# Eight modulation blocks in buffers of their own, two of them summed on VectorE, and attention values taken with 128 columns as weights

## What was changed

The first eight modulation blocks get buffers of their own: four lie over `h_hi` and `h_lo`, which are not yet written, four behind the first inputs. They are queued ahead of all other weights but `lat_q`, in groups. Blocks 4 and 5 are multiplied and summed over the 8 row tiles on VectorE, and their partition sums are taken by TensorE with a column of ones. The work on the context (its load, transposes, squares, norm) moves behind `lat_q`. In the first attention the weights of the values' matmuls are the 128 columns of two neighbouring heads; one half of the 128 output rows is the wanted head, the other half is not read. A PSUM bank now holds one head (4 items) and is evicted as 64 rows, twice as often. The partition sums of the ten later blocks move from item 27 to behind the attention.

```diff
+    ada_acc = r("ada_acc", [P, 2, 2, 256])
+    ada_w03 = r.over("ada_w03", [P, 4, UNIT], h_at)
+    ada_w47 = r("ada_w47", [P, 4, UNIT])
...
+            load(0)
+            for a in (0, 1, 4, 2):
+                load_ada(a)
+            sp.wait_ge(sem["ada_pairs_even"], 32)
+            for a in (3, 5):
+                load_ada(a)
+            sp.wait_ge(sem["ada_pairs_odd"], 32)
+            for a in (6, 7):
+                load_ada(a)
+            for u in range(1, first["merge1"] + 2):
                 load(u)
...
+            def ada_columns(a):
+                dve.wait_ge(sem[ADA_PAIR[a][0]], ADA_PAIR[a][1])
+                dve.wait_ge(sem["c_silu"], 2)
+                for k in range(KT):
+                    for i in range(2):
+                        dst, w = ada_acc[:, a - 4, i, :], ada_buffer(a)[:, k * 256:(k + 1) * 256]
+                        if k == 0:
+                            ins = V.tensor_scalar(dst, w, silu_c[:, k, i:i + 1], None, ALU.mult)
+                        else:
+                            ins = V.scalar_tensor_tensor(dst, w, silu_c[:, k, i:i + 1], dst, ALU.mult, ALU.add)
...
+            def ada_sums(a):
+                pe.wait_ge(sem["ada_by_vector"], a - 3)
+                bank_, at_ = ADA_AT[a]
+                for j in range(2):
+                    for i in range(2):
+                        ins = T.matmul(ps[:, bank_, at_ + 2 * j + i:at_ + 2 * j + i + 1], ada_acc[:, a - 4, i, j * P:(j + 1) * P],
+                                       con("ones")[:, 0:1], start=True, stop=True)
...
+            norm_sum(N_X)
+            ada_turn(0)
+            ada_mm(2)
+            ada_turn(1)
+            ada_mm(3)
+            ada_turn(2)
+            ada_mm(6)
+            ada_turn(3)
+            ada_sums(4)
+            spread(N_X)
+            ada_mm(7)
+            ada_sums(5)
+            ada_turn(6)
+            ada_turn(7)
...
+            wide_gemm(first["lat_q"], h_hi, h_lo, ready=after(sem["n_lo"], 0))
             pe.wait_ge(sem["c_in_done"], 16)
+            pe.wait_ge(sem["n_t"], KT)
             for k in range(KT):
-                if k < 4:
-                    pe.wait_ge(sem["xt_done"], 5 + k)
-                else:
+                if k >= 4:
                     pe.wait_ge(sem["ctx_t"], k - 3)
                 for tt in range(2):
                     ins = turn(ps[:, 4 + k % 4, tt * P:(tt + 1) * P], c_in[:, tt, k * P:(k + 1) * P])
...
+            for k in range(5):
+                piece(first["f0"], k)
+            pe.wait_ge(sem["ctx_t"], KT)
+            norm_sum(N_CTX, 2)
+            for k in range(5, KT):
+                piece(first["f0"], k)
+            spread(N_CTX, 2)
...
             u, v = first["lat_q"], first["lat_kv"]
             for j in range(2):
                 store_tile(u, j, lat_q[:, j, :])
             next_hi()
+            for k in range(KT):
+                act.wait_ge(sem["ctx_tr"], k + 1)
+                nc.scalar.activation(cT[:, k, :], ps[:, 4 + k % 4, 0:C], ACT.Copy).then_inc(sem["ctx_t"], 1)
...
-            return n // 8, n % 8 == 7
-        return 4 + (n - 32) // 4, n % 4 == 3
+        return n // 4, n % 4 == 3
...
-                            ins = T.matmul(ps[(h % 2) * 64:(h % 2 + 1) * 64, out_bank(n), tok],
-                                           v[:, kt, (h % 8) * 64:(h % 8 + 1) * 64], pT[:, n % 2, kt * P:(kt + 1) * P],
+                            ins = T.matmul(ps[:, out_bank(n), tok], v[:, kt, h // 2 * P:(h // 2 + 1) * P], pT[:, n % 2, kt * P:(kt + 1) * P],
                                            start=kt == 0, stop=kt == nk - 1)
...
-                    if kind == "one" and n == ADA_ITEM:
-                        modulation(0)
...
             attention("one", between=last_turns)
+            modulation(0)
             modulation(1)
```

More of the change, by code:

```diff
@@ L110, in build @@
     xT = fixed("xT", [P, KT, S])
+    h_at = at[0]
     h_hi = fixed("h_hi", [P, KT, S], F32R)
@@ L172, in build @@
     w_qb = r("w_qb", [P, 2, H1 * QK1])
+    w_kvb = r("w_kvb", [P, 1024])
     r = Region(60 * 1024)
@@ L313, in build, with block_of @@
     GATED = [(kind, j) for kind in ("sig", "proj") for j in range(4)]
-    def block(w, r0, kt, c0, cols):
+    def block_of(w, r0, kt, c0, cols):
         return w[r0:r0 + kt * P, c0:c0 + cols].rearrange("(k p) c -> p k c", p=P)
@@ L323, in wide @@
     def wide(phase, kind, w, r0, c0, tiles=2, split=True):
-        add(phase, kind, [(block(w, r0, KT, c0, 256), 0, KT, 256)], tiles, split)
+        add(phase, kind, [(block_of(w, r0, KT, c0, 256), 0, KT, 256)], tiles, split)
     ADA_BLOCK = [4, 5, 6, 7, 0, 1, 2, 3]
[L328 to L331, removed]
+    ADA_VECTOR = [4, 5]
+    ADA_PAIR = {0: ("ada_pairs_even", 32), 1: ("ada_pairs_even", 32), 4: ("ada_pairs_odd", 32), 2: ("ada_pairs_odd", 32),
+                3: ("ada_pairs_even", 64), 5: ("ada_pairs_even", 64), 6: ("ada_pairs_odd", 64), 7: ("ada_pairs_odd", 64)}
+    ADA_AT = {0: (2, 0), 1: (2, 4), 2: (2, 8), 3: (2, 12), 4: (3, 0), 5: (3, 4), 6: (5, 0), 7: (7, 0)}
+    ADA_TENSOR = [a for a in range(8) if a not in ADA_VECTOR]
+    wide("lat_q", "q", t["w_in"], 0, FOUR_W, 2)
     wide("f0", "f", t["w_in"], 0, 0)
@@ L347, in build @@
             continue
-        add("merge1", "wfa", [(block(t["w_fourier"], 0, 4, 256 * j, 256), 0, 4, 256),
-                              (block(t["w_mla_o"], 0, 4, 256 * j, 256), 1024, 4, 256)], 4)
+        add("merge1", "wfa", [(block_of(t["w_fourier"], 0, 4, 256 * j, 256), 0, 4, 256),
+                              (block_of(t["w_mla_o"], 0, 4, 256 * j, 256), 1024, 4, 256)], 4)
     for j in range(4):
@@ L356, in build @@
             wide("mlp", "down", t["w_down"], D * c, 256 * j)
-    add("ab", "ab", [(block(t["w_in_2"], 0, KT, COL_AB, P), 0, KT, P)], 1)
+    add("ab", "ab", [(block_of(t["w_in_2"], 0, KT, COL_AB, P), 0, KT, P)], 1)
     for p in range(4):
@@ L386, in build, with ada_buffer @@
     for j in range(11):
-        add("down2", "down2", [(block(t["w_down_2"], 256 * j, 2, 0, D), 0, 2, D)], 0)
+        add("down2", "down2", [(block_of(t["w_down_2"], 256 * j, 2, 0, D), 0, 2, D)], 0)
     NU = len(units)
     ada_units = [u for u in range(NU) if units[u].kind == "ada"]
+    def ada_buffer(a):
+        return ada_w03[:, a, :] if a < 4 else ada_w47[:, a - 4, :]
     BY_VECTOR = [12, 13, 14, 15]
@@ L568, in wait_raw_slot @@
                         sp.wait_ge(sem["w_lo_half"], lo_half_count(u - 2))
[L569 to L572, removed]
+                elif ada_units.index(u - 2) in BY_POOL:
+                    sp.wait_ge(sem["ada_by_pool"], BY_POOL.index(ada_units.index(u - 2)) + 1)
                 else:
-                    sp.wait_ge(sem["ada_by_vector"], BY_VECTOR.index(ada_units.index(u - 2) - 8) + 1)
+                    sp.wait_ge(sem["ada_by_vector"], BY_VECTOR.index(ada_units.index(u - 2)) + 3)
             def load(u, loop=None, src=None):
@@ L587, in _, with load_ada @@
             sp.dma_start(vec_in[0:VEC_N - VEC_SPLIT, 1, :], t["vec"][VEC_SPLIT:, :]).then_inc(sem["in_done"], 16)
-            for u in range(first["merge1"] + 2):
+            def load_ada(a):
+                sp.dma_start(ada_buffer(a).rearrange("p (k c) -> p k c", c=256),
+                             block_of(t["ada_w"], 0, KT, 256 * ADA_BLOCK[a], 256)).then_inc(sem[ADA_PAIR[a][0]], 16)
+            load(0)
[8 more added lines that the diff above has]
+            for u in range(1, first["merge1"] + 2):
                 load(u)
@@ L674, in modulate @@
             def modulate(a):
-                u, chain = ada_units[8 + a], 3 * BY_POOL.index(a)
+                u, chain = ada_units[a], 3 * BY_POOL.index(a)
                 pool.wait_ge(w_in_slot[u % 2], load_count[u])
@@ L802, in _ @@
                 squares(N_X, k, xT[:, k, :])
-            for k in range(KT):
-                act.wait_ge(sem["ctx_tr"], k + 1)
-                nc.scalar.activation(cT[:, k, :], ps[:, 4 + k % 4, 0:C], ACT.Copy).then_inc(sem["ctx_t"], 1)
             def ada_rows(a):
-                act.wait_ge(sem["ada_mm"], a + 1)
-                if a >= 2:
-                    act.wait_ge(sem["ada_tr"], a - 1)
+                i = ADA_TENSOR.index(a)
+                act.wait_ge(sem["ada_mm"], i + 1)
+                if i >= 2:
+                    act.wait_ge(sem["ada_tr"], ADA_TENSOR[i - 2] + 1)
@@ L829, in _ @@
-            act.wait_ge(sem["ada_mod"], 8)
-            norm_hi(N_X, h_hi, lambda k: mod[:, k, 0:1], range(6, KT))
-            next_hi()
+            ada_rows(0)
+            ada_rows(1)
+            act.wait_ge(sem["one_eps_done"], 1)
+            std_of(N_X, 1.0 / D)
+            act.dma_start(c_in[:, :, :], t["ctx"].rearrange("(a p) c -> p a c", p=P)).then_inc(sem["c_in_done"], 16)
+            ada_rows(2)
+            ada_rows(3)
+            ada_rows(6)
+            act.dma_start(bc[:, :], t["bc"]).then_inc(sem["bc_rope_done"], 16)
@@ new lines, in _ @@
```

(73 more changed lines are left out.)

100 lines of the change are left out of this document (38 added, 62 removed).

## The computation

```python
mod_x = jax.nn.silu(c) @ ada_w[l] + ada_b[l]
sh1, sc1, g1, sh2, sc2, g2 = jnp.split(mod_x[:, None, :], 6, axis=-1)
mod_c = jax.nn.silu(c_ctx) @ ada_w[l] + ada_b[l]
csh1, csc1, cg1, csh2, csc2, cg2 = jnp.split(mod_c, 6, axis=-1)
hc = modulate(rmsnorm(ctx, norm1_g[l]), csh1, csc1)      # 256 context tokens
kc, vc = mla_kv(kvlc, krc, kv_norm_g[l], w_kvb[l], k_gain[l], None)
hx = modulate(rmsnorm(x, norm1_g[l]), sh1, sc1)          # 512 tokens
px = hx @ w_in[l]                                        # 1024 -> D_IN
kx, vx = mla_kv(...); qx = mla_q(...)                    # 8 heads, 64 value columns each
att_x = latent_attention(qx, [kx, kc], [vx, vc])         # softmax(q k^T) v over 768 keys
y_x = merge_branches(fourier_mix(fx), att_x, gx, ...)
```

## Baseline

| what | number |
|---|---|
| median of 3 runs | 2325.43 us (2322.28 to 2327.88) |
| the profiled execution, its own time | 2328.51 us |
| its span | 2326.6 us |
| granted TensorE clock, mean | 0.982 |
| PE busy | 2240.3 us, 96% |
| DVE, ACT, POOL busy | 893.2, 830.4, 882.5 us |
| PE busy in the first of 40 slices (58 us each) | 6 tenths |
| DMA in the first two slices | 229 and 149 GB/s |

### Profiler output for the unedited kernel

How to read it: one execution, slowest core, us unless ns; L and a number is a source line. 1 busy time by engine, 2 the same in 40 slices (tenths; PEclk the granted TensorE clock), 3 DMA queues, 4 the chain that set the end, 5 groups by cost and what they waited for, 6 DMA issues and landing times.

```text
span 2326.6 us, 29170 instructions
## 1 busy us (share of the span) xinstructions
PE 2240.3 (96%) x11780; PEld 1862.3 (80%) x11780; DVE 893.2 (38%) x1411; ACT 830.4 (36%) x1208; POOL 882.5 (38%) x640
## 2 busy tenths in 40 slices
PE   6999999989999989989999999999999999999998
PEld 3767778878888868979797988888888988888887
DVE  2456855441211246474747320414143344222102
ACT  2455533232322335242424322535333443322212
POOL 0325953434444434030212144222254524444442
PEclk9989999999999999999999999999999999999998
DMA  6411333522233233020201022121232412322321
GB/s 229 149 54 55 127 102 103 169 73 91 91 96 102 91 110 96 19 73 9 101 19 55 19 91 92 54 94 52 100 118 91 135 50 90 107 90 94 104 90 55
DMA packets 179970, 205.93 MB, mean 89 GB/s; under 512 B 3364, under 2 KB 170768, under 8 KB 179472
## 3 DMA queue, kind: packets, MB, share of 16 engines
q1 hardware_dynamic: 176912, 195.17, 25.9%
q10 hardware_dynamic: 2944, 9.15, 1.1%
HBM read 198.01 MB, written 6.29 MB: 88 GB/s over the span
## 4 chain that ended last, share of the span: by engine, by line
PE 83%; DVE 6%; ACT 2%; POOL 2%; issue 1%; DMA 1%; ACTq 0%; DVEq 0%; SPq 0%
PE ps L2049 20%; PE ps L2051 20%; PE ps L2050 19%; PE ps L2158 3%; PE ps L2574 2%; PE ps L2565 2%; PE ps L2370 2%; POOL w_lo L670 2%; PE ps L2643 2%; PE ps L2572 2%; PE ps L2660 1%; PE ps L2152 1%; PE ps L2336 1%; PE ps L2096 1%; PE ps L2098 1%; PE ps L2097 1%
## 5 line engine op out<-in xcount | busy, mean ns | idle before, releaser
L670 POOL TENSOR_TENSOR w_lo<-raw,w_hi 128x512 fp32r<-128x512 f32 x586 | 780.3, 1363 | 1378.5 <-ACT w_hi L742 1378.5
L2049 PE MATMUL ps<-h_hi,w_hi 128*128 128x512 f32 x1384 | 560.4, 405 | 12.9 <-DVE h_lo L1389 4.2
L2051 PE MATMUL ps<-h_hi,w_lo 128*128 128x512 f32 x1384 | 544.3, 393 | 0.0
L2050 PE MATMUL ps<-h_lo,w_hi 128*128 128x512 f32 x1384 | 543.3, 393 | 0.0
L742 ACT ACTIVATE w_hi<-raw 128x2048 fp32r<-128x2048 f32 x150 | 285.7, 1905 | 373.5 <-PE ps L2051 365.7
L2049 PEld LDWEIGHTS ps<-h_hi,w_hi 128*128 128x128 f32 x1384 | 262.7, 190 | 74.1 <-issue 10.7
L2051 PEld LDWEIGHTS ps<-h_hi,w_lo 128*128 128x128 f32 x1384 | 262.4, 190 | 57.0
L2050 PEld LDWEIGHTS ps<-h_lo,w_hi 128*128 128x128 f32 x1384 | 263.0, 190 | 52.6 <-issue 1.5
L2049 PE MATMUL ps<-g_hi,w_hi 128*128 128x512 f32 x256 | 101.0, 394 | 0.0
L2051 PE MATMUL ps<-g_hi,w_lo 128*128 128x512 f32 x256 | 100.4, 392 | 0.0
L2050 PE MATMUL ps<-g_lo,w_hi 128*128 128x512 f32 x256 | 99.4, 388 | 0.0
(11 more groups left out here) (414 smaller groups left out, 3939.5 us busy)
## 6 DMA issues: line engine op xcount, KB each, us to landing
raw<-w_in SPq DMA_DIRECT2D x48, 1024.0 KB, 5.2
raw<-w_down SPq DMA_DIRECT2D x27, 1024.0 KB, 5.1
raw<-ada_w SPq DMA_DIRECT2D x24, 1024.0 KB, 5.2
raw<-w_gate_up SPq DMA_DIRECT2D x22, 1024.0 KB, 5.1
raw<-w_up SPq DMA_DIRECT2D x16, 1024.0 KB, 5.4
raw<-w_mkv SPq DMA_DIRECT2D x8, 1024.0 KB, 5.5
raw<-w_out SPq DMA_DIRECT2D x4, 1024.0 KB, 5.5
xT<-bias_band SPq DMA_DIRECT2D x2, 2048.0 KB, 9.9
```

The costliest lines, as they stand in the source:

```text
L670: ins = nc.gpsimd.tensor_tensor(w_lo[:, split_at[u] % 2, cols], raw[:, u % 2, cols], w_hi[:, split_at[u] % 2, cols].bitcast(F32), ALU.subt ...
L2049: T.matmul(out_, wh, hi, start=start, stop=False, skip_group_check=True)
L2050: T.matmul(out_, wh, lo, start=False, stop=False, skip_group_check=True)
L2051: return T.matmul(out_, wl, hi, start=False, stop=stop, skip_group_check=True)
```

## Measured

Run time stayed within half a per cent, down by 0.26%.

The kernel after the change takes 2319.78 us (median of 20 runs, 2313.05 to 2324.38); the kernel before, timed again beside it, 2325.11 us (20 runs, 2320.61 to 2327.91). The ratio is 0.9974, with a 95% interval of 0.9966 to 0.9981, so by the ratio the change saves 0.26% or 6.0 us (4.4 to 7.9); the two medians lie 5.3 us apart. The forecast was a gain of 12 us and 2313 us; the range of 2304 to 2320 us just reaches the measured time.

What follows compares the result with a forecast made beforehand. TensorE's order, busy 96% of the span, was taken as the bound. Starting the first wide product about 21 us earlier, less 5 us context work, about 3 us waiting and 1 to 2 us behind attention, left about 12: 2313 us, range 2304 to 2320.

Steps and rivals of the forecast that it cites:

- the forecast of where that product begins: Kernel start: first wide product at 46 to 49 us instead of 68.78 us, about 21 us earlier.
- the 5 in its sum: Kernel start: 5 us for the transposes of x, added to their start at 11.2 us in estimating the first wide product's start.
- its main claim: From the first transposes on: whatever makes TensorE's first wide product begin earlier shortens everything behind it; about 21 us earlier.
- the moved context work: Behind the first wide product: context transposes, sums and spread give back 5 us, plus about 3 us of TensorE waiting for ScalarE.
- the load waits (7 us): Before the first wide product: TensorE's 7.0 us of waits for the modulation blocks' loads would go.
- two blocks less on TensorE: Before the first wide product: taking two of eight modulation blocks off TensorE saves 8 us.
- denser work would spare slow products: Modulation blocks on TensorE: denser work avoids some slow products; six blocks counted at 3.6 to 4.2 us each.
- values with 128 columns cost the same as with 64: First attention: values cost the same, as loading 64 columns takes 138 ns and 128 columns 140 ns for same-stage transposes.
- the strongest rival: Attention values: 128-column loads take 195 ns instead of 138, costing 22 us, about 2335 us; chance of slower 0.04.
- the ten sums behind the attention: Behind the attention: the ten blocks' sums stand in line with the next two blocks, costing 1 to 2 us.

## Looking back

### Why the direction held and the size did not

The direction held because less work and shorter waits stand ahead of the first wide product, whose weight unit is `lat_q`. The size did not, because the start's lead came out smaller in two steps.

The first step that failed is the forecast of where that product begins: at 46 to 49 us, about 21 us earlier. It began at 54.91 us, 13.9 us earlier. The 7 us that are missing are mostly load waits: the prediction took 7 us of them to vanish, and 5.1 us stayed. The transposes of x also took 6.6 us instead of the 5 in its sum.

The second is its main claim, that whatever makes this product begin earlier shortens everything behind it. The product began 13.9 us earlier (68.78 to 54.91 us), but what sets the end of that weight unit after the change is the chain in which VectorE and ScalarE make the modulated x, one tile of 512 columns in 1.5 us, and that chain began only 6.5 us earlier (59.72 to 53.19 us; ScalarE's first tiles, before and after):

```profile
59.72 1.33 ACT L786 ACTIVATE h_hi<-tmp,mod 128x512 fp32r<-128x512 f32 x2 [0.36 <-DVE mod L1424]
53.19 1.33 ACT L805 ACTIVATE h_hi<-tmp,mod 128x512 fp32r<-128x512 f32 x2 [0.81 <-DVE mod L1454]
```

Before, the chain had a start of 9 us on TensorE, hidden behind the last modulation blocks; after, 1.7 us. The chain takes 15.1 us in both. Before, TensorE did not wait for it and still had 5.1 us of products behind its last tile; after, it waited 3.0 us for tiles and had 3.5 us of products left. From the start of its first product to that of its last the unit took 16.6 us instead of 10.8, and 8.1 us of lead were left. Shown by moving the two starts apart, on the kernel after with the partition sums of block 5 moved ahead of block 7's products: with ScalarE's first four tiles also put ahead of a copy that waits for block 7, the chain began at 50.1 instead of 53.0 us and the product at 55.6 instead of 54.7 us, and the unit ended at 68.2 instead of 70.8 us. That is more than the 1.4 us by which this end moves between two kernels with the same start. The load waits reach the end by the same way: with the next weight unit's load and the context's held back, the chain began at 49.0 us instead of 53.2 and the unit ended at 67.9 us instead of 71.7. The kernel with both edits took 2313.5 us, 0.9947 of before (0.9930 to 0.9964); with the sums alone moved it was 0.9957 (0.9941 to 0.9973), so the whole time does not confirm the 2.5 us.

That the time still fell just inside the range is luck: the attention, forecast at a loss of 1 to 2 us, gained, and the moved context work cost less than its 8 us.

Point by point:

- That the load waits (7 us) would vanish: wrong. 5.1 us stayed. The DMA engines moved 353 GB/s on average from 10 to 40 us, and the 8 MB of blocks share that with `lat_q`, x and, from 28 us, with the next weight unit and the context, which the change lets start before blocks 6 and 7 have landed. With those two loads held back block 6's products began at 38.1 instead of 40.6 us, the first wide product at 50.7 instead of 54.9 us (53.1 in another kernel with the start as after), and the kernel took 0.9957 of before instead of 0.9974. The Trainium skill, "DMA: Bandwidth & Descriptors", section "Specifications", gives about 358 GB/s as one core's limit from HBM. The 353 over 30 us agree with that, but it did not hold as a limit: the kernel before moved 382 GB/s from 10 to 20 us. The windows view, first the kernel before, then after (the last figures are the clock, the DMA share and GB/s):

```profile
10.00:20.00 10.00, 7.49 (x44) 5.83 (x45) 6.48 (x11) 2.55 (x5) 0.00 (x0) 1.00 1.05 382
10.00:40.00 30.00, 24.21 (x124) 14.99 (x124) 23.32 (x47) 9.55 (x15) 5.42 (x4) 1.00 1.09 353
```

- That two blocks less on TensorE are worth 8 us: right, 33.2 us for eight became 23.2 us for six.
- That denser work would spare slow products: right for the blocks, wrong behind them. Before, two blocks took 5.10 and 6.46 us where the others took 3.62; after, one took 5.30 us, and that is 2.6 of the 10 us above. But part of the first wide unit now ran at half clock, 0.63 us a product instead of 0.39. It mattered little there: with the waits filled by transposes that nothing reads the unit's first products ran at the full clock, and it ended only 0.7 us earlier; in another run it had the full clock throughout (granted 1.00 from 53 to 72 us) and still took 16.1 us up to the context's transposes, where after the change it takes 16.8.
- That the moved context work costs 5 us and a wait of 3 us: oversized. Its transposes took 4.2 us, in which 1.9 us are a wait for ScalarE's copies, the cause that was named; its sums and spread took 1.2 us, so 5.4 us in all. The six products behind the transposes ran at half clock, 1.3 us more, and a wait of 1.6 us for GpSimd's part of the weights, there before, was gone. That makes 5.1 us; the lead went from 8.1 to 3.3 us over that stretch, 4.8 us.
- That values with 128 columns cost the same as with 64, since their weight loads should: wrong, to the good side. An item takes 3.29 instead of 3.55 us. With 64 columns put back alone the period was 3.55 us again, and the kernel took 0.9994 of before (0.9980 to 1.0008) instead of 0.9974 (0.9966 to 0.9981): the width is worth about 4.7 us, as much as the traces differ over the attention. Part of 32 x 0.26 = 8.3 us turned into waits for VectorE, 3.6 instead of 1.4 us. The weight loads' own records are longer with 128 columns (192 against 138 ns), just what the strongest rival feared; it priced them at 22 us, but they lie under the products, and what counts is the distance between products.
- That the ten sums behind the attention cost 1 to 2 us: right. From the last values to the first Fourier product after is 9.1 us, and that product's group took 5.35 instead of 3.69 us at the half clock; before, the same sums, the slow item behind them and the last two blocks took 5.5 + 2.2 + 1.8 = 9.5 us. That is 1.3 us more.

Put together from the traces: 8.1 us at the end of the first wide unit, less 4.8 for the context, plus 4.7 - 1.3 = 3.4 for the attention, is 6.7 us; 6.0 were measured. The forecast was 21 - 8 - 1 = 12. The sum leaves out 3.8 us of lead that the trace of the kernel after gains between 110 and 198 us, where TensorE does the same work in both; there the granted clock was 0.93 instead of 0.86 from 100 to 150 us. The attention's part alone, on the kernel before, gained 2.3 us (from 4.9 to a loss of 0.2), which leaves about 3.7 us to the start.

What remains open: at two places in the chain a tile takes 2.5 us instead of 1.5, because ScalarE waits for the next shift, which VectorE adds only behind its earlier tiles; the first of them shows on TensorE as a wait of 1.57 us. No run took them out. With the waits filled, or with block 5's sums moved alone, the end of the first wide unit moved by 0.7 and 1.0 us, within the 1.4 us that it moves without an edit; their whole times were 0.9963 and 0.9957 of before, lower than the 0.9974 after the change, and no run shows why.

### What to carry to other kernels

When a change lets an engine start earlier, measure the gain at what feeds it: find the chain that ran ahead before, and see how much earlier that chain starts. An in-order queue can hold a chain by an unrelated instruction, so look at what stands ahead of the chain's first link on every engine, not only on the busiest one. And "load it all at once" only moves the wait if the queues are already full: order the bytes by when they are needed, and keep later ones back.

### What was not expected of the hardware

- A run of matmuls that uses only 64 of the array's columns between runs with 128 costs time at its borders: 0.09 us before, 0.11 us up to the transposes behind and 0.06 us after those, 0.26 us an item, with the same 12 records and the same 128 moving columns. The Trainium skill, "TensorEngine Tiling (Array Packing)", section "Key Properties", says that a change of the tiling mode drains TensorE. The measured extra at both borders agrees with that; how much of it is the drain no run separates.
- The Trainium skill, "TensorE: Matmul & The Clock Gate", section "LDWEIGHTS (loading the stationary operand)", has a weight load take time in proportion to its columns. The records of the values' loads go the same way, 138 ns for 64 and 192 ns for 128 columns, but less than in proportion, and the loads of 128 columns ahead of the transposes in the same stage show 141 ns. The item got shorter with the longer records nonetheless.
- The stretches at half clock fall differently from run to run. Of the 20 executions of the kernel after, the one with the highest span, 2322.6 us, had a mean granted clock of 0.978, and the one with the lowest, 2311.3 us, had 0.983; over all 20 clock and span go together with a correlation of -0.92. That is 11 us between executions of one program, nearly twice the effect of this change. So the lead of one profile at a late milestone (8.4 us at the end here, 12.3 us at its highest) is not the gain: only many runs tell it.
